# z inside the backward scan, x transposes and dt's chain inside the projection, no C for the context, and later diagonal matrices made by GpSimd

**Profiler page.** One profiled execution on the slowest core, in us unless ns is written; L12 is line 12 of the kernel. 1 busy time (PEld: TensorE's weight loads), 2 busy tenths in 40 slices (PEclk: granted clock), 3 DMA queues, 4 the chain that ended last, 5 costly groups with the idle time before them and its releaser, 6 DMA issues.

```text
span 1134.2 us, 18137 instructions; the slowest of 8 cores (1120.4 to 1134.2 us)
## 1 busy us (share of the span) xinstructions
PE 967.0 (85%) x5806; PEld 497.3 (44%) x5885; DVE 500.7 (44%) x856; ACT 398.4 (35%) x763; POOL 324.6 (29%) x424
## 2 busy tenths in 40 slices
PE   1288999997899546877778899999999999999997
PEld 1144455543444533555544444444443444444443
DVE  3343312774564387899977851121101252111034
ACT  2244123442344444687866651111101211111021
POOL 5111000000110076798855641112011311222101
PEclk9999999998999856999989999999998999999999
DMA  9938544535770100000426356665354796787312
GB/s 211 192 97 155 39 103 66 56 42 70 94 95 6 60 11 1 3 4 3 77 62 148 108 93 79 80 80 66 59 76 62 115 197 82 109 114 103 58 46 112
DMA packets 102354, 91.73 MB, mean 81 GB/s; under 512 B 21592, under 2 KB 91672, under 8 KB 102136
## 3 DMA queue, kind: packets, MB, share of 16 engines
q0 software_dynamic: 90240, 55.63, 38.2%
q1 hardware_dynamic: 12024, 34.93, 9.7%
HBM read 137.39 MB, written 8.78 MB: 129 GB/s over the span
## 4 chain that ended last, share of the span: by engine, by line
PE 62%; DMA 11%; DVE 10%; issue 7%; ACT 4%; POOL 3%; DVEq 1%; ACTq 0%; POOLq 0%; SPq 0%
PE ps L1137 13%; PE ps L1144 13%; PE ps L1183 10%; PE ps L800 8%; DMA arena<-w_in 6%; DMA arena<-w_ada 4%; PE ps L826 4%; PE ps L786 4%; PE ps L1199 3%; DVE arena L1663 2%; DVE arena L1670 2%; DVE arena L1758 1%; ACT arena L1346 1%; DVE arena L1700 1%; PE ps L877 1%
## 5 line engine op out<-in xcount | busy, mean ns | idle before, releaser
L1137 PE MATMUL ps<-arena 128*128 128x512 bf16 x690 | 164.9, 379 | 1.8 <-DVE arena L1793 1.1
L1144 PE MATMUL ps<-arena 128*128 128x512 bf16 x690 | 165.1, 379 | 0.7
L800 PE MATMUL ps<-arena 128*128 128x512 bf16 (+2 forms) x647 | 142.4, 368 | 20.1 <-DMA arena<-w_in 15.5
L1814 DVE TENSOR_TENSOR arena<-arena,ps 128x512 bf16<-128x512 bf16 x88 | 60.5, 688 | 222.9 <-PE ps L1144 222.9
L1446 ACT ACTIVATE arena<-ps 128x512 bf16<-128x512 f32 x88 | 52.6, 597 | 239.0 <-PE ps L1137 239.0
L1183 PE MATMUL ps<-arena 128*128 128x512 bf16 x517 | 118.2, 385 | 4.2 <-DVE arena L1830 2.5
L1137 PEld LDWEIGHTS ps<-arena 128*128 128x128 bf16 x704 | 68.6, 98 | 83.7 <-issue 1.5
L1144 PEld LDWEIGHTS ps<-arena 128*128 128x128 bf16 x704 | 68.9, 98 | 83.1
L800 PEld LDWEIGHTS ps<-arena 128*128 128x128 bf16 (+1 forms) x664 | 65.0, 100 | 87.6 <-issue 26.2
L1183 PEld LDWEIGHTS ps<-arena 128*128 128x128 bf16 x528 | 52.1, 99 | 70.1 <-issue 10.9
L1555 DVE SCALAR_TENSOR_TENSOR arena<-arena 128x512 f32<-128x512 bf16 x102 | 76.6, 751 | 11.0 <-DVE arena L1555 0.5
(11 more groups left out here) (190 smaller groups left out, 1462.5 us busy)
## 6 DMA issues: line engine op xcount, KB each, us to landing
arena<-x SPq DMA_DIRECT2D x32, 512.0 KB, 5.2
arena<-w_ada POOLq DMA_DIRECT2D x12, 1024.0 KB, 12.3
arena<-w_gate POOLq DMA_DIRECT2D x22, 512.0 KB, 7.3
arena<-w_up POOLq DMA_DIRECT2D x22, 512.0 KB, 9.1
arena<-w_down POOLq DMA_DIRECT2D x44, 256.0 KB, 5.3
out<-arena SPq DMA_DIRECT2D x16, 512.0 KB, 2.7
arena<-w_in POOLq DMA_DIRECT2D x16, 256.0 KB, 9.6
arena<-dftc SPq DMA_DIRECT2D x8, 256.0 KB, 5.1
```

Of the source, the lines that this page charges most:

```text
L800: ins = pe.matmul(PB(pa)[0:wc, 0:ntok], lhsT=w[:, k, 0:wc], rhs=rhs, start=(k == 0), stop=(k == 7))
L1137: ins = pe.matmul(PB(gb), lhsT=wgs[n % 2][:, k, fi * 128:(fi + 1) * 128], rhs=h2T[:, k, tok0:tok0 + 512], start=(k == 0), stop=(k == 7))
L1144: ins = pe.matmul(PB(ub), lhsT=wus[n % 2][:, k, fi * 128:(fi + 1) * 128], rhs=h2T[:, k, tok0:tok0 + 512], start=(k == 0), stop=(k == 7))
L1814: dve.tensor_tensor(out=hT[:, fc, tg * 512:(tg + 1) * 512], in0=sg[tg], in1=PB(1 if tg == 0 else 3), op=ALU.mult).then_inc(*hid.inc(hh, fc ...
```

**Starting point.**

| | before |
|---|---|
| median of 3 runs | 1137.97 us (1130.44 to 1138.84) |
| the profiled execution, its own time | 1135.69 us |
| its span on the slowest core | 1134.2 us |
| TensorE matmul busy | 967.0 us (85%) |
| VectorE, ScalarE, GpSimd busy | 500.7, 398.4, 324.6 us |
| TensorE clock, mean of the eight cores | 0.940 to 0.960 of full speed |
| chain of waits, by engine | PE 62%, DMA 11%, DVE 10%, issue 7%, ACT 4%, POOL 3% |
| last projection matmul (dt's chunk) | ends near 366 us |
| first state matmul of the backward scan | 404.7 us |
| backward scan | about 404.7 to 446 us |

**Computes.**

```python
def mixer_inputs(h, w_in, conv_w, conv_b, rows, row_len, full):
    p = h @ (w_in if full else w_in[:, XBC_OFF:])
    ...
    xbc = jax.nn.silu(conv_rows(rest[..., :CONV_DIM], conv_w, conv_b, rows, row_len))   # 7 taps along a row
    dt_raw = rest[..., CONV_DIM:]
    ...
    return u_f, z, xs, Bm, Cm, dt_raw

def ssd_direction(xs, Bm, Cm, dt_raw, dt_bias, a_log, h0, with_output):
    dt = jax.nn.softplus(dt_raw + dt_bias)
    dA = dt * -jnp.exp(a_log)
    xdt = xs.reshape(b, L, SSD_HEADS, SSD_HEAD_DIM) * dt[..., None]
    return ssd_scan(xdt, dA, Bm, Cm, h0, with_output)

def reference(...):
    hc = modulate(rms_norm(ctx, g_pre_mix), sm_c, cm_c)              # 256 context tokens
    _, _, xs_c, B_c, C_c, dt_c = mixer_inputs(hc, ..., full=False)
    y_c, hf_c, hb_c = ssd_bidir(xs_c, B_c, C_c, dt_c, dt_bias, a_log, 0, 0, False)   # states only: C_c is not read
    hx = modulate(rms_norm(x, g_pre_mix), sm_x, cm_x)                # 2048 latent tokens
    uf_x, z_x, xs_x, B_x, C_x, dt_x = mixer_inputs(hx, ..., full=True)
    y_x, _, _ = ssd_bidir(xs_x, B_x, C_x, dt_x, dt_bias, a_log, hf_c, hb_c, True)
    y = rms_norm((y_x + xs_x * d_skip) * silu(z_x), g_ssd)
    x = x + gm_x * rms_norm(concat(fourier_mix(uf_x), y) @ w_out, g_post_mix)
    x = x + gf_x * rms_norm(swiglu(modulate(rms_norm(x, g_pre_ffn), sf_x, cf_x), ...), g_post_ffn)
```

**Change tried.**

- z is no longer an item of the projection. Its two matmul groups for a token tile run after each of the first 16 steps of the backward scan, into the two PSUM banks that the scores use later, and ScalarE applies the SiLU there.
- dt is computed token by token, straight into token order, with 144 matmuls of 24 columns (18 token tiles by 8) after item 15. Its chain of exp, ln, cumulative sums and transposes is spread over items 15 to 24, during the Fourier branch's projection.
- The x transposes (18 groups of six) stand behind later items of the projection and overwrite x in place; ScalarE copies all of them out. To make that possible hxT and xbcX are laid out by token tile.
- Chunks 18 to 21 (the C channels) are no longer computed for the context.
- The diagonal matrices from chunk 11 on are made by GpSimd instead of VectorE.
- The Fourier matmuls move behind the projection of chunk 11, a few to an item. The stage between projection and scan and its common waits are gone. The late parts of `w_ada` are requested with chunk positions 10 to 15 of `w_in` rather than 7 to 14, and VectorE convolves group 4 of chunks 14 to 20 rather than of the odd chunks.

```diff
         off_r1 = M.top
-        hxT = M.alloc([8, T], BF16)
+        hxT = M.alloc([16, 8, 128], BF16)
+        off_hcT = M.top
         hcT = M.alloc([8, CT], BF16)
         off_xbcX = M.top
-        xbcX = M.alloc([6, T], BF16)
+        xbcX = M.alloc([16, 6, 128], BF16)
...
-        chunks = [8, 9, 10, 0, 1] + list(range(11, 23))
+        chunks = [8, 9, 10, 0, 1] + list(range(11, 22))
         pos = {c: n for n, c in enumerate(chunks)}
         items = [(c, g) for g in range(5) for c in chunks[:3]]
         items += [(c, g) for c in (0, 1) for g in range(1, 5)]
-        items += [(h, i) for i in range(16) for h in (2, 3)]
-        items += [(c, g) for c in chunks[5:] for g in range(5)]
-        z_cols = {2: slice(0, 512), 3: slice(512, 768)}
+        items += [(c, g) for c in chunks[5:] for g in range(5) if c < 18 or g > 0]
         conv_items = [n for n, (c, g) in enumerate(items) if 8 <= c < 22]
 
-        by_dve = [n for n in conv_items if n >= 15 and (items[n][1] == 2 or (items[n][1] == 4 and items[n][0] % 2 == 1))]
+        by_dve = [n for n in conv_items if n >= 15 and (items[n][1] == 2 or (items[n][1] == 4 and 14 <= items[n][0] < 21))]
         by_pe = [n for n in conv_items if n not in by_dve]
-
-        late = {n: c - 14 for n, (c, g) in enumerate(items) if c >= 14 and c < 22 and g == 4}
-        dft_at = items.index((2, 0)) + 3
+        conv_outs = [[m for m in (n - 1, n - 4) if m >= 15 and m in (by_pe if m == n - 1 else by_dve)] for n in range(len(items) + 4)]
+        last_out = items[[m for outs_ in conv_outs for m in outs_][-1]]
+
+        late = {n: c - 14 for n, (c, g) in enumerate(items) if c >= 14 and g == 4}
+        atok_at = items.index((11, 3))
+        dft_mid_at = atok_at + 8
+        dft_step = {dft_mid_at + 1 + i // 2: (i // 2 * 2, i // 2 * 2 + 1) for i in range(8)}
+        yf_at = dft_mid_at + 5
+        xtok_at = {n: k for k, n in enumerate([n for n in range(items.index((15, 0)), len(items)) if n not in late][:NCH])}
...
+        def proj_over(eng):
+
+            eng.wait_ge(*modv.at(11))
+            eng.wait_ge(*xtok_a.at(NCH - 1))
+            eng.wait_ge(*pevac_a.at(*last_out))
...
+        def pool_diag(pool, c):
+            if 8 <= chunks[pos[c] - 3]:
+                before = chunks[pos[c] - 3]
+                pool.wait_ge(*conv.at(*[items[m] for m in by_pe if items[m][0] == before][-1]))
+            for k in range(7):
+                ins = pool.tensor_scalar(out=dg[pos[c] % 3][:, k, :], in0=ident, scalar1=convw_col[:, c - 8, k:k + 1], scalar2=None,
+                                         op0=ALU.mult)
+            ins.then_inc(*diag.inc(c - 8))
+
+        def pool_ada_late(pool, q):
+            t = q + 4
+            if q == 0:
+                pool.wait_ge(*dft_ps.at(7))
+            if q >= 2:
+                pool.wait_ge(*ada.at(t - 2))
+            pool.dma_start(out=wa2[q % 2], in_=wada_v[:, :, t * 512:(t + 1) * 512]).then_inc(*wa2_ld[q % 2].landed(t))
...
             pool.memset(padc, 0.0).then_inc(*pads.inc())
+            pool.dma_start(out=wdt, in_=win_v[:, :, 2816:2840]).then_inc(*wdt_ld.landed())
             for i in range(NCH):
                 pool_rstd(pool, i)
-            pool.wait_ge(*ada.at(3))
-            pool.dma_start(out=wz, in_=win_v[:, :, 256:1024]).then_inc(*wz_ld.landed())
-            for p in range(3, 17):
+            for p in range(3, 16):
                 pool_win(pool, p)
-                if 7 <= p < 15:
-                    q = p - 7
-                    t = q + 4
-                    if q == 0:
-                        pool.wait_ge(*dft_ps.at("mid"))
-                    if q >= 2:
-                        pool.wait_ge(*ada.at(t - 2))
-                    pool.dma_start(out=wa2[q % 2], in_=wada_v[:, :, t * 512:(t + 1) * 512]).then_inc(*wa2_ld[q % 2].landed(t))
+                if p >= 5:
+                    pool_diag(pool, chunks[p])
+                if p == 7:
+                    pool.wait_ge(*fold.at("odd"))
+                    pool.dma_start(out=wz_lo, in_=win_v[:, :, 256:768]).then_inc(*wz_ld.landed("lo"))
+                    pool.dma_start(out=wz_hi, in_=win_v[:, :, 768:1024]).then_inc(*wz_ld.landed("hi"))
+                if p >= 10:
+                    pool_ada_late(pool, p - 10)
+            pool_ada_late(pool, 6)
+            pool_ada_late(pool, 7)
...
-            if c in z_cols:
-                pe.wait_ge(*wz_ld.at())
-                pe.wait_ge(*proj_out(n - 2))
-                width = z_cols[c].stop - z_cols[c].start
-                for k in range(8):
-                    ins = pe.matmul(PB(pa)[:, 0:width], lhsT=hxT[:, k, gidx * 128:(gidx + 1) * 128], rhs=wz[:, k, z_cols[c]],
-                                    start=(k == 0), stop=(k == 7))
-                ins.then_inc(*proj.inc(c, gidx))
-                return
...
+                if n == 15:
+                    pe_dt_raw(pe)
+                elif n == 18:
+                    pe_dt_sums(pe)
+                elif n == 23:
+                    pe_hlT(pe, 0, hlA, (7, 4))
+                    pe_hlT(pe, 1, hlU, (5, 6))
+                if atok_at <= n < atok_at + 8:
+                    pe_atok(pe, n - atok_at)
+                elif n == dft_mid_at:
                     pe_dft_mid(pe)
+                elif n in dft_step:
+                    for i in dft_step[n]:
+                        pe_dft(pe, i)
+                if n in xtok_at:
+                    pe_xtok(pe, xtok_at[n])
...
+        def pe_dt_raw(pe):
+            pe.wait_ge(*wdt_ld.at())
+            pe.wait_ge(*hx_a.at(4, 5))
+            pe.wait_ge(*hx_v.at(4, 7))
             for cc in range(NCH):
-                ins = pe.matmul(PB(0)[:, cc * 24:(cc + 1) * 24], lhsT=dtr[0:24, cc * 128:(cc + 1) * 128], rhs=ident32[0:24, 0:24],
-                                start=True, stop=True)
+                for k in range(8):
+                    h = hcT[:, k, cc * 128:(cc + 1) * 128] if cc < 2 else hxT[:, cc - 2, k, :]
+                    ins = pe.matmul(PB(4)[:, cc * 24:(cc + 1) * 24], lhsT=h, rhs=wdt[:, k, :], start=(k == 0), stop=(k == 7))
             ins.then_inc(*dts_ps.inc("raw"))
-            for cc in range(7):
-                pe_xtok(pe, cc)
+
+        def pe_dt_sums(pe):
             pe.wait_ge(*dts_v.at("dA"))
-            cum = PB(1)[:, 0:NCH * 24].rearrange("p (c h) -> p c h", c=NCH)
+            cum = PB(5)[:, 0:NCH * 24].rearrange("p (c h) -> p c h", c=NCH)
             pe.matmul(cum[:, :, 0:12], lhsT=triF, rhs=dA[:, :, 0:12], start=True, stop=True)
             pe.matmul(cum[:, :, 12:24], lhsT=triB, rhs=dA[:, :, 12:24], start=True, stop=True)
-            pe.matmul(PB(2)[:, 0:NCH * 24], lhsT=ones32, rhs=flat(dA), start=True, stop=True).then_inc(*dts_ps.inc("cum"))
-            for cc in range(7, 12):
-                pe_xtok(pe, cc)
-            pe_hlT(pe, 0, hlA, (3, 4))
-            pe_hlT(pe, 1, hlU, (5, 0))
-            for cc in range(12, NCH):
-                pe_xtok(pe, cc)
+            pe.matmul(PB(6)[:, 0:NCH * 24], lhsT=ones32, rhs=flat(dA), start=True, stop=True).then_inc(*dts_ps.inc("cum"))
+
+        def pe_z(pe, i):
+
+            for half, (bank, w, n) in enumerate(((SC[0], wz_lo, 512), (SC[1], wz_hi, 256))):
+                pe.wait_ge(*wz_ld.at("hi"))
+                if i < 15:
+                    pe.wait_ge(*zev.at(i + 1, half))
+                for k in range(8):
+                    ins = pe.matmul(PB(bank)[:, 0:n], lhsT=hxT[:, i, k, :], rhs=w[:, k, :], start=(k == 0), stop=(k == 7))
+                ins.then_inc(*zmm.inc(i, half))
...
                 pe_state(pe, cc, 1, n % 2, ST0 if n % 2 == 0 else Y0)
                 if n + 2 < NCH:
                     pe_btok(pe, n + 2)
+                if n < 16:
+                    pe_z(pe, 15 - n)
+            pe.wait_ge(*zev.at(0, 1))
...
+        def act_z(act, i):
+            for half, bank in enumerate(SC):
+                act.wait_ge(*zmm.at(i, half))
+                part = slice(512 * half, 512 + 256 * half)
+                act.activation(out=z_tok[:, i, part], in_=PB(bank)[:, 0:part.stop - part.start], func=AF.Silu).then_inc(*zev.inc(i, half))
...
+                    if n == 16:
+                        dve_dt_raw(dve)
+                    elif n == 18:
+                        dve_dA(dve)
+                    elif n == 20:
+                        dve_acs(dve)
+                    elif n == 21:
+                        dve_hl(dve)
+                    elif n == 22:
+                        dve_fold(dve)
```

More of the change, by code:

```diff
@@ L189, in build @@
         xbcBC = M.alloc([8, T], BF16)
-        off_xbcc = M.top
-        xbcc = M.alloc([14, CT], BF16)
-        dtr = M.alloc([T + CT], F32)
+        off_ctx = M.top
+        xctx = M.alloc([2, 6, 128], BF16)
+        bctx = M.alloc([4, CT], BF16)
+        wz_hi = M.alloc([8, 256], BF16)
+        off_ctx_end = M.top
+        ea = M.alloc([NCH, 24], F32)
+        wstt = M.alloc([NCH, 24], F32)
+        eaend = M.alloc([NCH, 24], F32)
+        wdt = M.alloc([8, 24], BF16)
         mark_c = M.top
```

(151 more changed lines are left out.)

198 lines of the change are left out of this document (84 added, 114 removed).

**Forecast.** TensorE was taken to bound the kernel up to 360 us, then a half-idle 38 us stage and a VectorE-bound backward scan; -104 + 33 + 16 = -55 us gave 1083 us, 8 times in 10 between 1066 and 1106.

**After the run.** Run time went down by 5.8%.

| | before | after |
|---|---|---|
| median | 1138.4 us (1130.44 to 1139.09, 4 runs) | 1070.79 us (1069.22 to 1071.16, 4 runs) |
| ratio | | 0.9419, 95% interval 0.9375 to 0.9462 |
| span of the profiled execution, slowest core | 1134.2 us (core 4) | 1067.6 us (core 7) |
| TensorE matmul busy | 967.0 us (85%) | 938.8 us (88%) |
| VectorE, ScalarE, GpSimd busy | 500.7, 398.4, 324.6 us | 490.2, 399.6, 381.4 us |

The account below looks back on a forecast made before the run.

Parts of the forecast that it names:

- backward scan: Scan steps: with z added, TensorE bounds them at 3.3 to 3.5 us each, 16 x 1.0 = 16 us more.
- the stage between: Between last projection matmul and first state matmul: 38 us less 4 us to start the scan, 34 us saved.
- dt's own chunk: Projection: the separate chunk for dt is removed, 8 us saved.
- C for the context: Projection: C is no longer computed for the context, about 6 us saved.
- waits for loads: Projection: most of the 15.5 us context items wait for w_in goes, about 14 us, as w_ada loads stop delaying it.
- z out of the projection: Projection: removing z saves 29.4 + 16.6 us busy less its overlap, about 42 us.
- x transposes in the projection: Projection: the x transposes moved into it add 10 us.
- 144 small matmuls for dt: Projection: dt's 144 small matmuls add about 12 us.
- dt's sums and transposes: Projection: the sums and transposes for dt add 5 us.
- new waits on ScalarE and VectorE: Projection: new waits of TensorE on these two engines add about 6 us.
- bring nothing by themselves: Diagonal matrices: moving them takes VectorE work off a stretch where VectorE isn't the limit, so no gain by itself.
- The strongest way to end slower: Backward scan: clock stays at 0.50, z costs 45 us more; with as much again of projection waits, about 1155 us.

**Why the prediction was right, and where its terms were not.**

The time forecast was 1083 us with a range of 1066 to 1106 us; it came out at 1070.79 us, a gain of 67.6 us for the 55 us forecast. The direction and the main mechanism were right. That the sum came so near is in part luck: one term lost 11.7 us against the forecast and five others won 22.5 us.

The main cause is that two stretches in which TensorE stood half idle were removed or filled. The larger is z: its 41.6 us of matmuls left the projection, where TensorE was full, for the backward scan, which VectorE's chain bound at about 2.4 us a step with TensorE half idle at clock 0.50. The kernel after with z multiplied ahead of that scan instead of inside it took 1100.87 us, ratio 0.9702 instead of 0.9419, and its forward scan started 30.1 us later. The other is the stage between projection and scan: with dt's chain and the x transposes put back there the kernel took 1088.41 us, ratio 0.9600, forward scan 16.3 us later. With both put back it took 1118.3 us, ratio 0.9845, against 0.9439 for the kernel after beside it: 46 us of the 68 us. The other 20 us or so were taken apart by no run; the table puts them down to dt's own chunk, C for the context and the waits for loads.

Term by term, on core 7 of both traces:

| term | forecast | measured |
|---|---|---|
| z out of the projection, 16 x 2.60 us | -42 | -41.6 |
| the stage between, 39.2 us to 4.3 us | -34 | -34.9 |
| dt's own chunk, 4 x 1.73 + 0.87 us | -8 | -7.8 |
| C for the context, 4 x (0.87 + 0.77) us | -6 | -6.6 |
| waits for loads, 11.2 us to 8.9 us | -14 | -2.3 |
| x transposes in the projection, 18 x 0.34 us | +10 | +6.1 |
| 144 small matmuls for dt | +12 | +3.6 |
| dt's sums and transposes, 1.7 + 1.9 us | +5 | +3.6 |
| new waits on ScalarE and VectorE | +6 | +1.6 |
| backward scan, 44.9 us to 56.5 us | +16 | +11.6 |
| sum | -55 | -66.7 |
| forward scan and all behind it | 0 | +5.5 |

Measured from end to end that core gained 63.0 us, so the terms miss it by 1.8 us.

- **The step that failed** was "most of the 15.5 us for which context items wait for w_in, since the loads of w_ada no longer hold up that of the next chunk, about 14 us". The waits for w_in did go. But GpSimd now makes seven diagonal matrices, 7 x 0.74 = 5.2 us, ahead of each of the first six requests for w_ada, and TensorE waited 8.9 us for w_ada on core 7 (3.5 us on core 5). The 15.5 us were also the wait of one core, the slowest; the eight cores waited 4.3 to 15.5 us for w_in before, about 8 us in the median, and wait about 8 us in the median for w_ada now. What the step left out is that the change puts compute into the queue from which the loads are issued. With the requests moved ahead of the matrices, the two-column adaLN matmuls waited 0.0 us instead of 5.8 us for w_ada, and the forward scan began 6.2 us earlier.
- That the diagonal matrices, moved from VectorE to GpSimd, "bring nothing by themselves" was too kind. With them back on VectorE the forward scan began 4.1 us earlier (two profiles of the kernel after differ by 1.3 us in it), although TensorE then waited 2.9 us more for VectorE; the times, ratio 0.9401 against 0.9419, don't resolve it. The 77 matrices keep GpSimd busy for 55.8 us, and VectorE for 14.1 us. The Trainium skill's page "GPSIMD Engine Reference", section "3.1 Elementwise — side-by-side cycle accounting", has GpSimd slower than VectorE at elementwise work, 1.96 times for an fp32 addition. The traces agree on which is slower; by these busy times it is a factor of four for the matrices.
- **144 small matmuls for dt** were mis-sized: forecast 12 us, measured 3.59 us from first to last, 25 ns each, although each loads 128 columns of weights. The loads are 96 ns long in the trace but overlap. By the Trainium skill, "TensorE: Matmul & The Clock Gate", section "Back-to-back issue gap", a matmul of 1 to 64 columns is bound by an issue floor of about 25 ns; the trace agrees.
- **The x transposes** were taken from their busy time in the stage before, 10.3 us, where the clock was low (0.67 over these 39.2 us on core 7). At clock 1.00 six of them cost 0.34 us, 6.1 us in all.
- **The 38 us of the stage** were read between a matmul that ended near 366 us and the first state matmul of the chain of waits, 404.7 us; the first one in the trace came at 401.1 us on that core (35 us), as the chain had passed through GpSimd before. On core 7 the stage was 39.2 us, and the term came out right.
- **The backward scan** was forecast at 3.3 to 3.5 us a step, bound by TensorE at full clock; it is 3.16 us, bound by TensorE at clock 1.00. The strongest way to end slower, that the clock stays at 0.50 there, did not come about: on core 7 the granted clock is 0.84 in the first 10.8 us of the scan and 1.00 in the 10 us behind them, and TensorE is busy for 10.78 and 10.00 us of these. Its price of 2.8 us a step was also too low by its own terms: it left out the step's own matmuls, 0.7 us at full clock and 1.4 us at half, so a step would cost 5.2 + 1.4 - 2.4 = 4.2 us more, 67 us in all. The granted clock was 0.50 in the scan before, where TensorE was busy for half of the time, and again in the kernel after with z taken out of the scan.
- **Forward scan, output projection and FFN** stayed as they were to within 2.4 us (median core, 686.3 to 688.7 us; +5.5 us on core 7). TensorE there waits 1.6 us for w_up, which it did not before; no run took that apart.

So 11.7 us were lost on waits for loads, and 8.4, 3.9, 1.4, 4.4 and 4.4 us won on dt's matmuls, the transposes, dt's sums, the new waits and the scan. The matmuls of z were priced right, 2.60 us a tile; the other work moved on TensorE had been priced too high, and the one price of work moved to GpSimd had been set to nothing.

**What to carry to other kernels.**

Look for a stretch whose chain runs over another engine while TensorE idles at half clock, and put independent TensorE work there. Here it cost only what exceeded the step, 11.6 us for 41.6 us of matmuls, and the granted clock in the step rose from 0.50 to 1.00. A chain of short steps over several engines did better beside a stretch that TensorE bounds, a few links to an item, than in a stage of its own. Before an idle engine is given work, read what else its queue issues; if it issues loads, put the requests first.

**What the runs showed of the hardware.**

- 144 pairs of a 128-column weight load and a 24-column bf16 matmul ran in 3.59 us, 25 ns a pair, at clock 1.00, next to 216 ns for a 512-column matmul (1.73 us for eight).
- With z alone on TensorE, its 256 matmuls took 45.15 us. The mean granted clock was 0.83 from 320 to 330 us, and the first token tile took 4.42 us. At 1.00 a tile took 2.73 us, 2.60 us of matmuls and a wait of 0.13 us for ScalarE to empty the bank of 512 columns; with the scan's own matmuls between the tiles that wait is gone.
- Waits for one and the same load differ between cores of one execution: for w_ada the two-column matmuls waited 1.6 us on core 5, 1.9 us on core 1, 5.5 us on core 0 and 5.8 us on core 7. When the requests go out earlier they are 0.0 us on seven cores and 0.2 us on core 6.
